# Moving the second layer's adaLN modulation out of the layer's opening and into six merges

### Which function is being tuned?

```python
for l in range(2):                                   # DEPTH
    mod_lat = silu(c) @ w_ada[l] + b_ada[l]          # 1024 -> 3072: shift, scale, gate
    mod_ctx = silu(c_ctx) @ w_ada[l] + b_ada[l]
    u_c, gate_c = adaln_modulate(h_ctx, mod_ctx)     # layer_norm(h) * (1 + scale) + shift
    u_x, gate_x = adaln_modulate(h_lat, mod_lat)
    pc, px = split_proj(u_c @ w_in[l]), split_proj(u_x @ w_in[l])
    # four branches (gated delta net, hyena, grouped attention, differential attention)
    out_x = merge_branches((ya_x, yb_x, yc_x, yd_x), px['merge'], w_br[l], w_out[l])
    new_lat = post_norm(h_lat, gate_x * out_x, ln_g[l], ln_b[l])
    # the context's stream is finished in the first layer only; the second returns h_lat
```

### What does the change do?

The 24 pieces of the second layer's w_ada leave the stream and the opening. Each of the six chunks is loaded in a merge instead: chunks 0 to 3 in the four merges of the first layer, chunks 4 and 5 in the second and third merge of the second layer. Through each merge VectorE multiplies the chunk's rows by the condition and sums over the eight blocks of 128 (`mod_products`, between the steps of `mg_y`); TensorE then sums over the partitions by eight fp32 products with one moving column each, or one product with one stationary column for chunks 4 and 5, just ahead of the w_br pieces; VectorE copies the result from PSUM bank 4. The gate chunks are made for the latent condition alone. The opening's order is rewritten without the `ada` and `turn` steps, and splits of the second layer's weights start only once the first spectrum is stored.

```diff
@@ -147,64 +147,52 @@
         yield "put", 3, 1
         yield "u", 7, 0
         return
-    for q in range(4):
-        yield "ada", 0, q
-        if q % 2:
-            yield "sum", 3 + q // 2, 0
+    yield "ftab", 0, 0
+    yield "sum", 3, 0
+    yield "sum", 4, 0
     yield "nrm", 3, 0
-    yield "turn", 0, 0
-    for q in range(4):
-        yield "ada", 1, q
-        if q == 1:
-            yield "sum", 5, 0
-            yield "nrm", 4, 0
-            yield "gain", 3, 0
+    yield "tap", 0, 0
+    yield "sum", 5, 0
+    yield "gain", 3, 0
+    yield "nrm", 4, 0
+    yield "tap", 0, 1
+    yield "stat", 0, 0
+    yield "gain", 4, 0
     yield "nrm", 5, 0
-    yield "gain", 4, 0
-    yield "stat", 0, 0
-    yield "turn", 1, 0
-    for t in range(4):
-        yield "tap", 0, t
-        yield "ada", 2, t
-        if t == 0:
-            yield "gain", 5, 0
-        else:
-            yield "stat", t, 0
-    yield "turn", 2, 0
+    yield "tap", 0, 2
+    yield "stat", 1, 0
+    yield "gain", 5, 0
+    yield "tap", 0, 3
+    yield "stat", 2, 0
     yield "blk", 0, 0
+    yield "stat", 3, 0
+    yield "tap", 1, 0
+    yield "blk", 0, 1
     yield "stat", 4, 0
-    yield "tap", 1, 0
-    yield "ada", 3, 0
-    yield "blk", 0, 1
+    yield "tap", 1, 1
+    yield "put", 0, 0
     yield "stat", 5, 0
-    yield "tap", 1, 1
-    yield "ada", 3, 1
-    yield "put", 0, 0
     yield "blk", 0, 2
+    for i in range(3):
+        yield "unit", i, 0
     yield "tap", 1, 2
-    yield "ada", 3, 2
     yield "put", 0, 1
+    for i in range(3, 6):
+        yield "unit", i, 0
     yield "tap", 1, 3
-    yield "ada", 3, 3
-    yield "turn", 3, 0
-    for q in range(4):
-        yield "ada", 4, q
-        if q > 1:
-            for i in range(3 * q - 6, 3 * q - 3):
-                yield "unit", i, 0
     yield "blk", 1, 0
-    for q in range(4):
-        yield "ada", 5, q
-        yield "u", q, 0
-        if q == 0:
-            yield "blk", 1, 1
-        if q == 1:
-            yield "put", 1, 0
-            yield "blk", 1, 2
-        if q == 2:
-            yield "put", 1, 1
-    for q in range(4, 8):
-        yield "u", q, 0
+    yield "u", 0, 0
+    yield "u", 1, 0
+    yield "blk", 1, 1
+    yield "u", 2, 0
+    yield "u", 3, 0
+    yield "put", 1, 0
+    yield "blk", 1, 2
+    yield "u", 4, 0
+    yield "u", 5, 0
+    yield "put", 1, 1
+    yield "u", 6, 0
+    yield "u", 7, 0
 
 
 def projecting(l):
...
@@ -304,6 +292,14 @@
             for x, at in enumerate(LOW_AT[l])}
 CHAIN_LOW = {at: c for c, at in IN_CHAIN.items()}
 LAYER_AT = [sum(x[0] < l for x in STREAM) for l in range(DEPTH)]
+MOD_CHUNK = {(0, 0): 0, (0, 1): 1, (0, 2): 2, (0, 3): 3, (1, 1): 4, (1, 2): 5}
+MOD_AT = list(MOD_CHUNK)
+MOD_AHEAD = 2
+
+
+def mod_rows(c):
+
+    return 2 if c < 4 else 1
 
 
 class Lane:
...
@@ -524,6 +520,10 @@
             yv = sb("yv", [P, TOK], stack=m)
             sg = sb("sg", [P, KT, TOK], stack=m)
             sil_s = sb("sil_s", [P, max(SCAN_SILU), TOK], stack=m)
+            mod_w = sb("mod_w", [P, 1024], stack=m)
+            mod_part = sb("mod_part", [P, 2, 512], stack=m)
+            mod_bias = sb("mod_bias", [1, 512], stack=m)
+        sil_flat = sil_s[:, :, :].rearrange("p a t -> p (a t)")
         with ExitStack() as m:
             mb_hi = sb("mb_hi", [P, KT - EARLY, TOK], f32r, m)
             mb_lo = sb("mb_lo", [P, KT - EARLY, TOK], f32r, m)
...
@@ -695,6 +695,15 @@
 
             return 2 * p if p < 2 else 4 + (p - 2) * (2 * n * len(segs(l == 0)) - 4) // (phases - 4)
 
+        def mod_raw(q):
+
+            return sil_flat[:, TOK:TOK + 1024] if q % 2 else mod_w[:, :]
+
+        def mod_due(l, n, q):
+
+            before = MOD_AT.index((l, n))
+            return 16 * (3 + 2 * before + q // 2 + 1 + (before + 1) * (q % 2))
+
         block = es.enter_context(nc.Block())
 
 
...
@@ -806,11 +815,27 @@
                 stored_by(stored[0])
                 w = TOK if l == 0 else LAT
                 x = silu_ahead(l, n)
+                for q in range(MOD_AHEAD):
+                    mod_load(l, n, q)
                 for d in range(KT):
                     if d < WOVEN:
                         sp.dma_start(sg[:, d, 0:w], logits[l, n, d, :, 0:w]).then_inc(sg_ld[d // 4], 16)
                     pieces(1 if d >= x else 0)
+                    if d in (x + 4, x + 5):
+                        mod_load(l, n, d - x - 2)
                 pieces(1)
+
+            def mod_load(l, n, q):
+
+                if (l, n) not in MOD_CHUNK:
+                    return
+                c = MOD_CHUNK[l, n]
+                if q >= MOD_AHEAD:
+                    sp.wait_ge(sems["md_used"], 4 * MOD_AT.index((l, n)) + q - MOD_AHEAD + 1)
+                if q == 1:
+                    b = A["b_ada"][DEPTH - 1][0:1, c * 512:c * 512 + 512]
+                    sp.dma_start(mod_bias[0:1, :], b).then_inc(mod_ld[1], 16)
+                sp.dma_start(mod_raw(q), A["w_ada"][DEPTH - 1, c, q]).then_inc(mod_ld[q % 2], 16)
 
             def layer_inputs(l):
                 load(fz, A["zT"], "ld_par")
...
@@ -828,14 +853,13 @@
                     if kind == "ada" and (a, b) in ((0, 3), (1, 0), (2, 0), (3, 0), (4, 0), (5, 0)):
                         if a >= 2:
                             sp.wait_ge(sems["ada_row"], 6 * l + a - 1)
-                        elif a == 0 and l:
-                            sp.wait_ge(sems["wo_t"], 2 * NT)
-                        sp.dma_start(bada[:, a % 2, :], A["b_ada"][l][:, a * 512:(a + 1) * 512]).then_inc(bada_ld[a % 2], 16)
+                        sp.dma_start(bada[:, a % 2, :], A["b_ada"][l][:, a * 512:(a + 1) * 512]).then_inc(mod_ld[a % 2], 16)
                     if kind == "ada" and (a, b) == (3, 1) and l == 0:
                         parity_table(fctab, "ld_c")
-                    if kind == "ada" and (a, b) == ((2, 0) if l else (4, 1)):
-                        if l:
-                            sp.wait_ge(sems["wo_h"], NT)
+                    if kind == "ada" and (a, b) == (4, 1):
+                        class_table(ftab, "ld_ftab")
+                    if kind == "ftab":
+                        sp.wait_ge(sems["wo_h"], NT)
                         class_table(ftab, "ld_ftab")
                     if kind == "ada":
                         pieces(1)
...
@@ -1406,6 +1430,18 @@
                 freed["mg_sg"] = freed.get("mg_sg", 0) + WOVEN
                 project(full, "mg_sg")
                 ln.take("mg_y", BT)
+                if (l, n) in MOD_CHUNK:
+                    ln.take("md_part")
+                    claim(4)
+                    if MOD_CHUNK[l, n] < 4:
+                        for j in range(4):
+                            for r in range(2):
+                                last = pe.matmul(ps[:, 4, 2 * j + r:2 * j + r + 1], mod_part[:, r, j * P:(j + 1) * P],
+                                                 ones[:, 0:1], start=True, stop=True)
+                    else:
+                        last = pe.matmul(ps[0:1, 4, :], ones[:, 0:1], mod_part[:, 0, :], start=True, stop=True)
+                    ln.done(last, "ada_t")
+                    lend("ada_mod", 4)
                 for p in range(4):
                     hi, lo = piece()
                     for dd in range(2):
...
@@ -1706,6 +1742,8 @@
 
                 while high[0] < len(CONV_AT):
                     c, s = high[0], CONV_AT[high[0]]
+                    if s >= open_to[0]:
+                        return
                     if c >= CONV and CONV_AT[c - CONV] >= used[0]:
                         return
                     if any(IS_RAW[x] for x in range(used[0], s - RAW + 1)):
...
@@ -1840,6 +1878,7 @@
                     if kind == "put":
                         st, t0, nt, o = groups(l)[a]
                         n = stage[0] - 1
+                        open_to[0] = sum(x[0] <= l for x in STREAM)
                         ln.take("f_stage")
                         for i in range(2):
                             act.dma_start(A["hs"][l, st, o, 2 * b + i],
...
@@ -2309,14 +2348,12 @@
 
             def row(l, n):
 
-                dve.wait_ge(bada_ld[n % 2], 16 * (3 * l + n // 2 + 1))
+                dve.wait_ge(mod_ld[n % 2], 16 * (3 * l + n // 2 + 1))
                 dst = mrow[:, n % 2, :] if n < 4 else grow[:, (n - 4) * 512:(n - 3) * 512]
                 ln.done(tt(dst, ps[0:2, 6 + n % 2, :], bada[:, n % 2, :], ALU.add), "ada_row")
 
-            def modulation(n):
-
-                ln.take("ada_t")
-                t = ps[:, 6 + n % 2, 0:8].rearrange("p (j r) -> p j r", r=2)
+            def modulation(n, t):
+
                 if n < 2:
                     ln.done(dve.tensor_copy(mod[:, 4 * n:4 * n + 4, :], t), "ada_mod")
                 else:
...
@@ -2407,7 +2444,8 @@
                         ln.piece()
                         row(l, a)
                     if kind == "turn":
-                        modulation(a)
+                        ln.take("ada_t")
```

(55 more changed lines are left out.)

### Where does the old version spend its time?

How to read it: one execution, slowest core, us unless ns; L and a number is a source line. 1 busy time by engine, 2 the same in 40 slices (tenths; PEclk the granted TensorE clock), 3 DMA queues, 4 the chain that set the end, 5 groups by cost and what they waited for, 6 DMA issues and landing times.

```text
span 2811.5 us, 50275 instructions
## 1 busy us (share of the span) xinstructions
PE 2659.4 (95%) x21222; PEld 2123.3 (76%) x21222; DVE 1589.4 (57%) x2784; ACT 1005.1 (36%) x1642; POOL 561.9 (20%) x232
## 2 busy tenths in 40 slices
PE   7899999999999999999999989899899999999998
PEld 1388778888888888887787538777778787888676
DVE  4846677527554443435747764667637754352856
ACT  0335444322222343224532234454343333432542
POOL 0122000120113211321023512200031132242132
PEclk9999999999999999999999999999999999999999
DMA  8421000332222112220034552100053331231133
GB/s 261 150 69 44 20 23 22 108 116 98 79 87 90 61 53 100 80 91 27 31 120 147 194 190 75 46 26 25 25 186 114 101 109 57 92 125 61 35 117 116
DMA packets 95166, 250.97 MB, mean 89 GB/s; under 512 B 11010, under 2 KB 28804, under 8 KB 94432
## 3 DMA queue, kind: packets, MB, share of 16 engines
q1 hardware_dynamic: 84170, 219.56, 23.1%
q10 hardware_dynamic: 10774, 28.19, 2.8%
HBM read 205.12 MB, written 35.26 MB: 85 GB/s over the span
## 4 chain that ended last, share of the span: by engine, by line
PE 74%; DVE 15%; ACT 4%; issue 3%; DMA 3%; ACTq 0%; SPq 0%; DVEq 0%
PE ps L983 18%; PE ps L984 17%; PE ps L985 17%; PE ps L1570 4%; PE ps L991 4%; PE ps L1597 2%; PE ps L1000 2%; PE ps L1123 2%; DVE t_gcv L2280 1%; PE ps L1012 1%; DMA t_raw<-in_w_ada 1%; PE ps L1580 1%; PE ps L1077 1%; PE ps L1594 1%; PE ps L1169 1%
## 5 line engine op out<-in xcount | busy, mean ns | idle before, releaser
L944 POOL TENSOR_TENSOR t_wlo<-t_raw,t_whi 128x1024 fp32r<-128x1024 f32 x217 | 535.1, 2467 | 2178.5 <-ACT t_whi L1703 2178.5
L983 PE MATMUL ps<-t_u_hi,t_whi 128*128 128x512 f32 (+1 forms) x2368 | 862.6, 364 | 16.9 <-issue 5.4
L984 PE MATMUL ps<-t_u_lo,t_whi 128*128 128x512 f32 (+1 forms) x2368 | 834.4, 352 | 0.3 <-issue 0.3
L985 PE MATMUL ps<-t_u_hi,t_wlo 128*128 128x512 f32 (+1 forms) x2368 | 830.4, 351 | 0.0
L1703 ACT ACTIVATE t_whi<-t_raw 128x1024 fp32r<-128x1024 f32 x235 | 248.2, 1057 | 793.7 <-PE ps L985 680.2
L983 PEld LDWEIGHTS ps<-t_u_hi,t_whi 128*128 128x128 f32 x2368 | 449.6, 190 | 89.3 <-issue 19.7
L985 PEld LDWEIGHTS ps<-t_u_hi,t_wlo 128*128 128x128 f32 x2368 | 447.9, 189 | 63.5
L984 PEld LDWEIGHTS ps<-t_u_lo,t_whi 128*128 128x128 f32 x2368 | 449.7, 190 | 57.1 <-issue 3.3
L2903 DVE TENSOR_REDUCE t_amx<-ps 128x1 f32<-128x768 f32 (+1 forms) x120 | 101.5, 846 | 150.3 <-PE ps L1570 149.8
L1774 ACT ACTIVATE t_grp<-ps 128x512 f32<-128x512 f32 (+2 forms) x236 | 103.8, 465 | 221.4 <-PE ps L1000 103.0
L2280 DVE SCALAR_TENSOR_TENSOR t_gcv<-ps,t_par,t_gcv 128x511 f32<-128x511 f32 (+1 forms) x132 | 82.9, 628 | 106.1 <-ACT t_gcv L1774 102.1
(11 more groups left out here) (301 smaller groups left out, 3840.4 us busy)
## 6 DMA issues: line engine op xcount, KB each, us to landing
t_raw<-in_w_in SPq DMA_DIRECT2D x184, 512.0 KB, 3.6
t_raw<-in_w_ada SPq DMA_DIRECT2D x48, 512.0 KB, 4.5
t_raw<-in_w_br SPq DMA_DIRECT2D x32, 512.0 KB, 3.9
t_raw<-in_w_out SPq DMA_DIRECT2D x24, 512.0 KB, 4.4
t_sg<-gate_logits SPq DMA_DIRECT2D x28, 384.0 KB, 4.5
hs<-t_hstage ACTq DMA_DIRECT2D x20, 512.0 KB, 3.6
t_hring<-hs SPq DMA_DIRECT2D x20, 512.0 KB, 5.6
t_prob<-t_pT ACTq DMA_DIRECT2D x56, 128.0 KB, 2.1
```

Source lines behind the costliest of these rows:

```text
L944: pool.tensor_tensor(lo, raw[:, s % RAW, :], hi.bitcast(f32), ALU.subtract)\
L983: pe.matmul(o, lh, rh, start=first, stop=False)
L984: pe.matmul(o, lh, rl, start=False, stop=False)
L985: return pe.matmul(o, ll, rh, start=False, stop=last)
```

### What were the times without the change?

| | before |
|---|---|
| time, median of 3 | 2821.73 us (2821.01 to 2824.57) |
| span of the profiled execution | 2811.5 us |
| TensorE matmuls busy | 2659.4 us, 95% |
| VectorE busy | 1589.4 us, 57% |
| ScalarE busy | 1005.1 us, 36% |
| GpSimd busy | 561.9 us, 20% |
| raw w_ada products, both layers (L1123) | 95.3 us in 192 records |
| chain that ended last | PE 74%, DVE 15%, ACT 4%, issue 3%, DMA 3% |

### What was expected?

It took TensorE as the bound nearly everywhere, with TensorE, VectorE and weight loads taking turns in the second layer's opening; 22 us won less 18 us in merges (14 and 4) made 4 us faster, 2817 us, range 2803 to 2829.

### Did it help?

Change in run time: +1.5%.

The change took 2860.44 us (median of 4 runs, 2858.05 to 2865.86) against 2821.37 us (4 runs, 2812.78 to 2824.57) for the kernel before. The ratio is 1.0149, 95% interval 1.0131 to 1.0167: 39 us slower. The span of the profile of before, 2811.5 us, fits the fastest of its runs (2812.78 us), and that of after, 2864.1 us, belongs to the slowest of its own (2865.86 us), so the two spans differ by 52.6 us.

A forecast was written before the change was run, and what follows sets the result against it.

The forecast's parts named there:

- The opening: Second layer's opening: 24 raw pieces leave TensorE, VectorE's work stays; 24 us less 2 us of lower clock, 22 us won.
- VectorE's products fit into the idle time between the merge's steps: First layer's merges: a step has 4.32 us of idle VectorE, room for four products of 0.68 us; three of four sets hide.
- VectorE's last set: First layer's merges: starts at about 569.9 us, takes 2.7 us plus a 1.2 us bias sum, ends about 1 us after fifth projection.
- the two merges of the second layer: Second layer's merges with a chunk: one product, a copy and the handshake cost about 2 us each, 4 us with nothing else.
- TensorE's block: First layer's merges: 16 records of one-column products at 1.98 us, then some 0.5 us waiting for bank 4.
- the clock in the opening: Second layer's opening: TensorE, idle in the first part, falls to a clock of 0.50, costing 2 us of the gain.
- The loads "may take a little": All merges with a chunk: 2 MB more per merge in front of the gate loads may take a little of the 4 us.
- The prediction's own case against itself: Merges and opening: one-column products at 0.19 us, last set slowed by GpSimd, low clock through spectrum blocks; 2830 us; slower 0.17.

### Why was the prediction wrong?

The main cause of the slowdown is a wait: in each of six merges TensorE stands ahead of the w_br products until VectorE has finished the last quarter of the chunk's products (its last set of four), 25.3 us in all, and its clock falls to half after the pause. With the reduction moved behind the w_br products in five merges, all arithmetic kept, the kernel took 2822.4 us instead of 2860.4; with only TensorE's wait put back in front of them it took 2858.3 us. So the wait and the slower clock after it are worth 34 to 36 us; without them the change would be near a draw.

Point by point:

- The opening: predicted a gain of 22 us; the trace shows 19 (96.5 us before, 77.3 after), and with the rewritten opening alone, the second layer's modulation left out, the kernel ran 26 us faster (ratio 0.9909, 21 to 30 us). Right. The first spectrum block started 23.8 us after the last product of the output projection, and the prediction had 24. What it had small was the clock: the average grant was 0.62 for the first 24 us, and the first block took 6.35 us instead of 3.63.
- VectorE's products fit into the idle time between the merge's steps: right. The loads with VectorE's products took 2805.7 us, the loads alone 2805.8.
- VectorE's last set was to end "about 1 us after the fifth projection", the last work that TensorE has ahead of the w_br products: this is the step that failed, with the two merges of the second layer, which were given no wait at all. TensorE waited 7.0, 5.7, 1.8 and 1.8 us in the first layer's merges and 2.4 and 6.6 us in the second layer's. The 1.8 us are what an undisturbed merge has, and the prediction's own figures came near it: a set that starts at 569.9 us and takes 2.7 and 1.2 us ends at 573.8, and the fifth projection ends at 572.3, which is 1.5 us and not 1. The rest in the first layer comes from the loads: with VectorE's products, TensorE's wait and block all kept but nothing loaded, the four waits were 1.8 us each. In the change ScalarE's first split of the first merge waited 7.7 us for weights queued behind the chunk's loads, the gate tile for VectorE stood behind that split and came 2.0 us late, and two sets then waited 1.7 and 1.1 us for their own pieces. In the second layer the waits do not come from the loads: 9.0 us in the change, 9.2 us with nothing loaded.
- What a late start does next: VectorE's steps then run back to back, and GpSimd's pass, which before the change fell on the first multiply of each step (2.49 us instead of 0.96), falls on the set, 4.9 us instead of 2.87. So little is caught up before the last set. The first merge adds up to within 0.1 us: beyond the 1.8 us the wait is 5.1 us, and these are 2.0 us of late gate tile, 2.8 us of waits for pieces and 3.2 us by which the collisions with GpSimd cost more on the sets than on the multiplies, less 2.8 us of idle time between VectorE's steps that was used up. The Trainium skill, page "SBUF — State Buffer", section "🔬 SBUF: two separate sides", says that a VectorE operation with two SBUF inputs and a GpSimd operation that reads SBUF hold a shared pair of ports exclusively, one blocking the other for a whole instruction. The trace agrees: the sets of 5.01, 4.88 and 4.95 us in the first merge each overlap a GpSimd pass of 2.4 to 3.0 us, and within them single products take up to 2.89 us where others take 0.75. In the second layer, with 5.4 us a projection, the same collision makes VectorE late without any load: 6.7 us of wait in its second merge with nothing loaded.
- TensorE's block, the reduction of 16 records: predicted 2.0 us and 0.5 us of handshake. At full clock it takes 1.68 us and 0.3 us, better than predicted. In the change it took 3.54, 3.54, 3.04 and 1.92 us in the first layer's merges, since the granted clock had fallen to half, 1.2 GHz, after the pause, and the w_br products behind it went on at 0.43 us instead of 0.23 for several us. Over six merges they took 10.5 us more. A pause alone does this: with the wait put back and the block left behind the w_br products, these took 7.5 us more in five merges. How much the block of one-column products adds is open. With the block ahead and the wait for the sums taken out, the clock fell after the block in one of the two merges in which VectorE was in time. That kernel took 2843.5 us, since a second wait stood behind the first: the copy that frees the block's PSUM bank for the first w_br product comes after the last set in VectorE's order, and TensorE stood for 5.4 us in the first merge instead of 7.0. The prediction allowed for the clock in the opening alone. The Trainium skill, page "TensorE: Matmul & The Clock Gate", section "What's actually happening", has 1.2 GHz as the state of an idle engine and full speed as what activity brings; by that rule a pause in front of a dense stretch is paid for twice, and the trace agrees.
- The loads "may take a little": added to the rewritten opening with no products and no reduction, they took 14 us (0.9909 to 0.9957). The chunk's first pieces go out ahead of the gate logits and weights with which a merge starts. The traces of these two kernels show 10 us of it, 6.4 of them in the second merge of the second layer. Through VectorE's lateness the loads cost more, 21 us of the change in all (1.0149 against 1.0076 with nothing loaded).
- The prediction's own case against itself was 2830 us, with slower one-column products, a last set slowed by GpSimd and a low clock in the opening. It was the right place at a quarter of its size (9 us over before, where 39 were measured), since it was not followed to what TensorE does meanwhile.

The sum as measured, in ratios to the kernel before: opening -0.0091, loads +0.0048, VectorE's products +0.0005, the reduction with its wait ahead of w_br +0.0187; together +0.0149. Of the last term 0.0058 stays when the block stands behind. In us the last term is 53, and the traces lay out 52 of them: 25.3 us of waits, 14.9 us of reduction, 2.9 us of handshake and 8.9 us by which the w_br products are longer than with VectorE's products and no reduction.

### What carries over to other kernels?

When side work is spread over the idle slots of one engine, ask who waits for its last part, and where: the same 16 records cost 36 us more in the handover between two stages than behind the products that follow it, and a bank lent to the slow engine is a second such wait. Cost a pause of the bound engine as the pause plus the slow stretch after it, and follow extra loads through the queue order to the engine that starts late because of them.

### What did the runs show that I had not expected?

VectorE's 62 us of added products in the six merges left the time unchanged as long as TensorE did not wait for them (2805.7 against 2805.8 us). A pause of TensorE of only 1.8 us in the third merge was followed by 16 records in 3.04 us instead of 1.68. With nothing loaded, waits of 1.8 us in each of the first layer's merges and 9.2 us in the second layer's, the kernel was still 47 us above the one with the rewritten opening alone. And loads that leave most of the DMA's time unused still cost 14 us: in the change's first merge the DMA share is 0.40 up to the first w_br product and 0.05 after it, but the chunk's first 1 MB is issued ahead of the merge's own weights. That the place in the queue is what costs is argued from the traces; no kernel with the same loads issued later was run.
